# A two-layer decoder trunk: the start with the first two weight units in pieces and the squares on GpSimd

## What was changed

The first two units are loaded in three pieces each (columns of k = 0, 1; 2, 3; and 4 to 7), placed between the tiles of x, and the first 64 columns of vec come apart from the rest. ScalarE and VectorE split each piece as it comes (`first_split`), and TensorE waits piece by piece, with unit 0 and unit 1 taking turns from k = 0 on. GpSimd makes all eight squares, into a buffer sq_c with one place for each tile. VectorE adds four of them behind the last h_lo, one behind the split of half 4 and two behind the first copy of acc. The sum of all eight goes through one product per half of the columns, and these two products stand behind the first half of unit 2. The warm-up is 8 matmuls instead of 12.

```diff
--- before.py
+++ after.py
@@ -277,6 +277,8 @@
 
 
         raw_ready = [sem(f"raw_ready{i}") for i in range(4)]
+        first_in = [sem(f"first_in{i}") for i in range(4)]
+        first_hi, first_lo = sem("first_hi"), sem("first_lo")
         hi_ready = sem("hi_ready")
         lo_ready = sem("lo_ready")
         half_done = sem("half_done")
@@ -288,6 +290,7 @@
         evac = sem("evac")
         x_in = [sem(f"x_in{k}") for k in range(KD)]
         vec_in = sem("vec_in")
+        vec_rest_in = sem("vec_rest_in")
         const_in = sem("const_in")
         const_a = sem("const_a")
         const_c = sem("const_c")
@@ -389,13 +392,32 @@
                 sp_q.dma_start(raw[n % 4][:, 0:kt_ * P], src[u + 4 * i, :, :]
                                ).then_inc(raw_ready[n % 4], 16)
 
-            sp_q.dma_start(vec[:], dram["vec"]).then_inc(vec_in, 16)
+            def first_piece(u, ks, done):
+
+                w = slice(ks[0] * P, ks[1] * P)
+                sp_q.dma_start(raw[u][:, w], dram["w_in_ab"][u, :, w]).then_inc(done, 16)
+
+            def x_tile(k):
+
+                sp_q.dma_start(x[:, k, :], dram["xT"][:, k, :]).then_inc(x_in[k], 16)
+
+            first_piece(0, (0, 2), first_in[0])
+            sp_q.dma_start(vec[:, 0:V_CONVA], dram["vec"][:, 0:V_CONVA]).then_inc(vec_in, 16)
+            first_piece(1, (0, 2), first_in[1])
+            x_tile(1)
+            first_piece(0, (2, 4), first_in[2])
+            first_piece(1, (2, 4), first_in[3])
+            x_tile(2)
+            x_tile(3)
+            first_piece(0, (4, 8), raw_ready[0])
+            first_piece(1, (4, 8), raw_ready[1])
+            for k in range(4, KD):
+                x_tile(k)
+            sp_q.dma_start(vec[:, V_CONVA:NV], dram["vec"][:, V_CONVA:NV]).then_inc(vec_rest_in, 16)
             for name, units, kt_ in PHASES:
                 if name == "in_ab":
-                    for u in range(units):
+                    for u in range(2, units):
                         unit(name, u, 0)
-                        for k in {0: (1,), 1: range(2, KD)}.get(u, ()):
-                            sp_q.dma_start(x[:, k, :], dram["xT"][:, k, :]).then_inc(x_in[k], 16)
                         if u == 3:
                             sp_q.dma_start(ident[:], dram["c_ident"]).then_inc(const_in, 16)
                             sp_q.dma_start(st_a[:], dram["st_a"]).then_inc(const_in, 16)
@@ -432,11 +454,14 @@
 
         @block.tensor
         def _(pe):
-            def half(m, off, out, moving, kt_base, start, stop, tile_waits=None, ks=None, signal=1, ts=(0, 1), done=None):
+            def half(m, off, out, moving, kt_base, start, stop, tile_waits=None, ks=None, signal=1, ts=(0, 1), done=None,
+                     split_done=None):
 
                 n, half_, _, kts = half_of(m + off if isinstance(off, int) else m)
                 slot = slot_of(n) if isinstance(off, int) else n % 2
-                if ks is None or 0 in ks:
+                if split_done is not None:
+                    pe.wait_ge(*split_done)
+                elif ks is None or 0 in ks:
                     pe.wait_ge(lo_ready, m + 1 + off)
                 for k in ks or range(kts):
                     wc = slice(half_at(slot, half_) + k * P, half_at(slot, half_) + (k + 1) * P)
@@ -479,12 +504,11 @@
 
                 m = 2 * UNIT0[name]
                 if norm == 0:
-                    for k, u in [(0, 0), (1, 0), (0, 1), (1, 1)] + [(k, u) for k in range(2, 8) for u in range(2)]:
-                        e = k // 4
+                    for k, u in [(k, u) for k in range(8) for u in range(2)]:
+                        e, piece = k // 4, min(k // 2, 2)
                         half(m + 2 * u + e, 0, u, h, 4 * e, e == 0, e == 1, tile_ready(0) if u == 0 else None,
-                             ks=[k % 4], signal={(0, 3): 1, (0, 7): 1, (1, 7): 2}.get((u, k), 0))
-                    for t in range(2):
-                        stats(0, t)
+                             ks=[k % 4], signal={(0, 3): 1, (0, 7): 1, (1, 7): 2}.get((u, k), 0),
+                             split_done=(first_lo, 2 * piece + u + 1) if piece < 2 else (lo_ready, 2 * u + 2))
                     return
                 pre = norm // 2
                 if pre == 2:
@@ -537,8 +561,11 @@
 
                 i = (norm + 1) // 2
                 pe.wait_ge(sq_added, AD0[i] + KD - 1 + (KD - 3 if norm % 4 == 1 and t else 0))
+                if norm == 0:
+                    pe.matmul(A[t][:, 0:H], ones[:], S[2][:, cols(t)], start=True, stop=True).then_inc(stat_done, 1)
+                    return
                 pe.matmul(A[t][:, 0:H], ones[:], S[2][:, cols(t)], start=True, stop=False)
-                if t == 0 and norm:
+                if t == 0:
                     pe.wait_ge(sq_cols, i)
                 else:
                     pe.wait_ge(sq_ready, SQ0[i + 1])
@@ -637,7 +664,7 @@
                 extra.setdefault(17 + 2 * s, []).append(lambda s=s: probs_transposed(s))
                 extra.setdefault(18 + 2 * s, []).append(lambda s=s: attention_out(s))
             pe.wait_ge(set_up, 3)
-            keep_warm(12)
+            keep_warm(8)
             first_pair("in_ab", 0)
             pe.wait_ge(const_in, 48)
             for u in range(2, 18):
@@ -645,6 +672,9 @@
                 for e in range(2):
                     m = 2 * u + e
                     half(m, 0, u % 2, h, 4 * e, e == 0, e == 1)
+                    if m == 4:
+                        stats(0, 0)
+                        stats(0, 1)
                     for f in extra.get(m, []):
                         f()
 
@@ -924,18 +954,25 @@
             act.preload_act_table_set("natural_log_exp_and_others")
             act.wait_ge(set_up, 3)
             act.wait_ge(vec_in, 16)
+
+            def first_split(i):
+
+                piece, u = divmod(i, 2)
+                act.wait_ge(first_in[i] if piece < 2 else raw_ready[u], 16)
+                w = slice(2 * piece * P, (2 * piece + (2, 2, 4)[piece]) * P)
+                to = half_at(0, piece // 2)
+                to = slice(to + 2 * (piece % 2) * P, to + (2 * (piece % 2) + (2, 2, 4)[piece]) * P)
+                i_ = act.copy(w_hi[u][:, to], raw[u][:, w])
+                i_.then_inc(*((first_hi, 1) if piece < 2 else (hi_ready, 2)))
+
             for k in range(KD):
                 act.wait_ge(x_in[k], 16)
                 c = gain_col(MIX_PRE, 0) + k
                 act.activation(h_hi[:, k, :], x[:, k, :], ACT.Copy, scale=vec[:, c:c + 1]).then_inc(h_hi_ready, 1)
-                if k < 2:
-                    split(2 * k, 0)
-                    split(2 * k + 1, 0)
-                if k == 7:
-                    split(4, 0)
-                for s in {0: (), 1: (), 2: (0, 1)}.get(k, (k - 1, k) if k == 7 else (k - 1,)):
-                    buffer_free(0, s)
-                    act.activation(S[s % 2][:], x[:, s, :], ACT.Square).then_inc(sq_ready, 1)
+                for i in {0: (0, 1), 1: (2, 3), 3: (4, 5)}.get(k, ()):
+                    first_split(i)
+            split(4, 0)
+            act.wait_ge(vec_rest_in, 16)
 
 
             def exps(s):
@@ -1385,21 +1422,30 @@
             def square_added(k):
 
                 dve.wait_ge(sq_ready, k + 1)
-                if k == 1:
-                    dve.tensor_tensor(S[2][:], S[0][:], S[1][:], ALU.add).then_inc(sq_added, 2)
-                else:
-                    dve.wait_ge(sq_added, k)
-                    dve.tensor_tensor(S[2][:], S[2][:], S[k % 2][:], ALU.add).then_inc(sq_added, 1)
+                if k > 1:
+                    dve.wait_ge(sq_added, k - 1)
+                dve.tensor_tensor(S[2][:], sq_c[:, 0, :] if k == 1 else S[2][:], sq_c[:, k, :], ALU.add
+                                  ).then_inc(sq_added, 1)
+
+            def first_split(i):
+
+                piece, u = divmod(i, 2)
+                dve.wait_ge(*((first_hi, i + 1) if piece < 2 else (hi_ready, 2 * u + 2)))
+                w = slice(2 * piece * P, (2 * piece + (2, 2, 4)[piece]) * P)
+                to = half_at(0, piece // 2)
+                to = slice(to + 2 * (piece % 2) * P, to + (2 * (piece % 2) + (2, 2, 4)[piece]) * P)
+                i_ = dve.tensor_tensor(w_lo[u][:, to], raw[u][:, w], w_hi[u][:, to], ALU.subtract)
+                i_.then_inc(*((first_lo, 1) if piece < 2 else (lo_ready, 2)))
 
             dve.wait_ge(vec_in, 16)
             for k in range(KD):
                 h_lo_tile(0, k, gain_col(MIX_PRE, 0))
-                if k < 2:
-                    split(2 * k, 0)
-                    split(2 * k + 1, 0)
-                if k >= 2:
-                    square_added(k - 1)
+                for i in {0: (0, 1), 1: (2, 3), 3: (4, 5)}.get(k, ()):
+                    first_split(i)
+            for k in range(1, 5):
+                square_added(k)
             split(4, 0)
+            square_added(5)
 
             def first_pair(name, outs):
 
@@ -1407,9 +1453,12 @@
                 for u, out in enumerate(outs):
```

(12 more changed lines are left out.)

## The computation

```
def rms_norm(x, g):
    y = x * rsqrt(mean(x * x, axis=-1) + EPS) * g

def run_trunk(x, ...):                      # 512 prompt tokens + 8 x 4 sample tokens, D_MODEL = 1024
    h = rms_norm(x, norm_mix_pre[0])
    h, gb, gc, q, k, v = split(h @ w_in_ab) # the first product: 1024 x 2304
    ...                                     # conv + window attention, output product, ConvFFN,
    ...                                     # HGRN2 layer, output product, ConvFFN
```

## The kernel as it stood

| | before |
|---|---|
| median of 3 runs | 1335.91 us (1335.89 to 1336.49) |
| span of the profiled execution | 1333.3 us |
| PE (TensorE matmul) busy | 1313.6 us (99%) |
| DVE (VectorE) busy | 801.9 us (60%) |
| ACT (ScalarE) busy | 596.3 us (45%) |
| POOL (GpSimd) busy | 182.7 us (14%) |
| chain of work that ended last | PE 92%, DVE 4%, ACT 2%, issue 1% |

### Its profile

How to read it: one execution, slowest core, us unless ns; L and a number is a source line. 1 busy time by engine, 2 the same in 40 slices (tenths; PEclk the granted TensorE clock), 3 DMA queues, 4 the chain that set the end, 5 groups by cost and what they waited for, 6 DMA issues and landing times.

```text
span 1333.3 us, 32755 instructions
## 1 busy us (share of the span) xinstructions
PE 1313.6 (99%) x13052; PEld 1281.7 (96%) x13052; DVE 801.9 (60%) x1458; ACT 596.3 (45%) x1207; POOL 182.7 (14%) x319
## 2 busy tenths in 40 slices
PE   9999999999999999999999999999999999999997
PEld 9988999999999999997999999989999999999996
DVE  6476576655565632238988888868565566552224
ACT  5367355333333322237666666646433333332231
POOL 0111121111111100000211111111111111120000
PEclk9999999999999999999999999999999999999999
DMA  8312231323232322222332233332133222332211
GB/s 292 116 48 64 88 88 59 88 89 94 80 93 79 124 87 87 81 64 86 105 108 96 96 97 102 106 114 65 49 94 94 85 88 79 100 122 87 88 42 68
DMA packets 39686, 123.24 MB, mean 92 GB/s; under 512 B 4232, under 2 KB 12168, under 8 KB 39496
## 3 DMA queue, kind: packets, MB, share of 16 engines
q1 hardware_dynamic: 35400, 111.92, 26.9%
q10 hardware_dynamic: 4048, 10.00, 2.2%
q0 software_dynamic: 176, 0.44, 0.1%
HBM read 113.78 MB, written 8.57 MB: 92 GB/s over the span
## 4 chain that ended last, share of the span: by engine, by line
PE 92%; DVE 4%; ACT 2%; issue 1%; DMA 0%; POOL 0%; DVEq 0%; ACTq 0%; SPq 0%
PE acc L449 85%; PE aux L753 1%; PE aux L781 1%; PE aux L606 0%; PE aux L737 0%; PE aux L776 0%; DVE w_lo L1360 0%; DVE x L1582 0%; DVE mix L1577 0%; PE aux L789 0%; PE aux L527 0%; DVE h_lo L1369 0%; PE aux L628 0%; PE aux L618 0%; DMA raw<-in_w_in_ab 0%
## 5 line engine op out<-in xcount | busy, mean ns | idle before, releaser
L1360 DVE TENSOR_TENSOR w_lo<-raw,w_hi 128x512 fp32r<-128x512 f32 (+1 forms) x372 | 310.2, 837 | 324.9 <-ACT w_hi L874 324.7
L449 PE MATMUL acc<-h_hi,w_hi 128*128 128x272 f32 x2208 | 474.5, 292 | 3.0 <-DVE h_lo L1369 2.5
L449 PE MATMUL acc<-h_hi,w_lo 128*128 128x272 f32 x2208 | 464.7, 288 | 0.0
L449 PE MATMUL acc<-h_lo,w_hi 128*128 128x272 f32 x2208 | 463.2, 288 | 0.0
L449 PEld LDWEIGHTS acc<-h_hi,w_hi 128*128 128x128 f32 x2208 | 349.5, 188 | 15.4 <-issue 7.6
L874 ACT CAST w_hi<-raw 128x512 fp32r<-128x512 f32 (+1 forms) x372 | 236.3, 642 | 270.1 <-PE acc L449 264.8
L449 PEld LDWEIGHTS acc<-h_lo,w_hi 128*128 128x128 f32 x2208 | 349.9, 189 | 0.2
L449 PEld LDWEIGHTS acc<-h_hi,w_lo 128*128 128x128 f32 x2208 | 347.9, 189 | 0.0
L449 PE MATMUL acc<-g_hi,w_hi 128*128 128x272 f32 x704 | 153.1, 288 | 0.0
L449 PE MATMUL acc<-g_hi,w_lo 128*128 128x272 f32 x704 | 153.0, 289 | 0.0
L449 PE MATMUL acc<-g_lo,w_hi 128*128 128x272 f32 x704 | 152.3, 288 | 0.0
(11 more groups left out here) (254 smaller groups left out, 1335.1 us busy)
## 6 DMA issues: line engine op xcount, KB each, us to landing
raw<-in_w_up SPq DMA_DIRECT2D x88, 512.0 KB, 3.6
raw<-in_w_down SPq DMA_DIRECT2D x32, 704.0 KB, 4.1
raw<-in_w_in_c SPq DMA_DIRECT2D x32, 512.0 KB, 3.7
raw<-in_w_in_ab SPq DMA_DIRECT2D x18, 512.0 KB, 3.9
raw<-in_w_out_ab SPq DMA_DIRECT2D x8, 512.0 KB, 3.7
S<-in_state ACTq DMA_DIRECT2D x8, 512.0 KB, 3.7
o_ss<-Snew ACTq DMA_DIRECT2D x8, 512.0 KB, 2.6
raw<-in_w_out_c SPq DMA_DIRECT2D x8, 512.0 KB, 3.6
```

Of the source, the lines that this page charges most:

```text
L449: mm = pe.matmul(acc[out][:, t, 0:H], w[slot][:, wc], mv[:, kk_, t * H:(t + 1) * H], start=start and k == 0 and q == 0, stop=stop and k == ...
L1360: dve.tensor_tensor(w_lo[slot][:, to], raw[n % 4][:, cols], w_hi[slot][:, to], ALU.subtract).then_inc(lo_ready, 1)
```

## On the chip

Run time stayed within half a per cent, up by 0.40%.

The changed kernel took 1341.91 us (median of 5 runs, 1340.73 to 1342.65), the kernel before 1336.49 us beside it (1335.89 to 1338.28): ratio 1.0040, 95% interval 1.0029 to 1.0051. It is slower by about 5.4 us. The profiled execution of after took 1341.92 us, with a span of 1339.9 us.

A forecast was written before the change was run, and what follows sets the result against it. The prediction took TensorE to bound the kernel, in the first 22 us and behind; gains of 1.8 (earlier pair) and 0.9 (statistic) less 0.3 (copy wait) and 0.4 (slip) made 2.0 us, giving 1334.0 us, range 1333.1 to 1335.5.

The forecast's parts named there:

- about 12.4 us of work behind 5.05 us, ending near 17.5, just in time: VectorE's work before unit 2: about 12.4 us starting behind 5.05 us, finishing near 17.5 us, in time for TensorE.
- the other case: Before unit 2, GpSimd's squares slow VectorE's 12.4 us to 18.6; unit 2 starts at 24.3 us, total 1339 us; slower: 0.05.
- I expect the granted clock to stay 1.00: TensorE's clock at the start: stays 1.00 although the shorter warm-up ends near 5.0 us.
- Unit 2 waits for the first of two copies by 0.3 us: TensorE at unit 2's start: waits for the first copy of acc, costing 0.3 us.
- 0.4 us of slip: Allowance for VectorE finishing late before unit 2: 0.4 us taken off the gain.
- The later tiles and pieces come ahead of need: First two units: one k costs TensorE 1.5 us, VectorE at most 0.78 plus 0.74, so later inputs cause no wait.
- the pair 1.8 us sooner: Matmuls of the first two units end at 18.3 instead of 20.12 us, gaining 1.8 us.
- Four products of 0.46 us become two: Statistic on TensorE: two products of 0.46 us instead of four, gaining 0.9 us.

## Review

### Why the prediction was wrong

The prediction was 1334.0 us, 2 us faster, at most 1335.5; the changed kernel took 1341.91 us against 1336.49, 5.4 us slower.

**Main cause: GpSimd's squares hold VectorE.** The prediction gave VectorE "about 12.4 us of work behind 5.05 us, ending near 17.5, just in time", out of durations with GpSimd quiet. It had the other case as the strongest way to the other side, VectorE slowed by half and 1339 us, and gave slower a chance of 0.05. That step failed. Where one of GpSimd's products x * x (1.1 us alone) ran beside a two-input instruction of VectorE, the two engines took turns, whole instructions at a time: a subtraction of 512 columns went from 0.65 to 1.58 us and an h_lo from 0.78 to 1.61. Over the eight h_lo and six splits that is 5.1 us (14.2 against 9.1 us with the squares on ScalarE). The sixth split (w_lo of a piece) ended at 16.1 us and the h_lo of k = 4 at 17.7, TensorE stood idle for 2.8 us before k = 4, and unit 2 started at 25.70 us instead of 21.95. Moving the squares alone, with everything else of the kernel before in place, took 1341.03 against 1335.79 us, as much as the whole change loses. Putting the squares back on ScalarE in the changed kernel removed the holds, but only 2 of the 5.4 us (1339.23 against 1335.79 us): the change has losses of its own besides, told below, which the holds had in part covered, so the parts don't add up. In size the other case of the prediction was right by and large: 5.1 us on top of 9.1 is more than half, and it had unit 2 at 24.3 us; the clock, which it left out, cost about the 1.4 us between that and 25.70.

**"I expect the granted clock to stay 1.00" was wrong.** It was 0.50 from 18.9 to 22.2 us. With five filler products in the idle stretch it stayed up, and the pair's last 48 matmuls took 6.26 instead of 7.78 us; only 0.85 us of that reached unit 2, and the median didn't move clearly (1341.35 us). In the changed kernel the fall is a consequence of the holds, and not a cause of its own. With the squares on ScalarE and 8 warm-up products the pair ran at half pace until 10.6 us in the profiled execution; with 12 it ran at full pace, and then fell in unit 2 behind a wait of 2.3 us, and the median was the same (1339.23 and 1339.42 us). The Trainium skill, "TensorE: Matmul & The Clock Gate", Part 1, puts it as "the default state is throttled, and activity releases the throttle"; the traces agree in that each fall here came behind idle time; not each idle stretch brought one (1.4 us before k = 2 in the changed kernel, for one, did not).

**"Unit 2 waits for the first of two copies by 0.3 us", with 0.4 us of slip, was too little.** Even with GpSimd quiet (squares on ScalarE), TensorE waited 1.65 us for the copy of acc (2.3 us with the warm-up of 12), since five additions and a split, begun only behind the last h_lo, stood ahead of it in VectorE's queue. With six additions back among the h_lo the copy waited for TensorE instead, unit 2 started at 20.53 us, and the median fell from 1339.42 to 1337.87 us. The prediction had counted the work on VectorE, but not that the additions were moved from gaps of the queue to its end, and not the gaps: with GpSimd quiet VectorE did 13.1 us of work up to that copy and waited another 3.3 us for h_hi in between, so the copy started at 21.5 and not at 17.5 us. (The same instructions at the prediction's own prices, 0.78 us for an h_lo, 0.37 and 0.65 for the splits and 0.72 for each of the five additions, give an estimate of 13.3 us; its 12.4 is short by about one addition.)

**"The later tiles and pieces come ahead of need", and the pair 1.8 us sooner, was wrong.** The first matmul came 0.4 us sooner in the changed kernel (6.62 us against 7.06) and at best 0.7 us sooner. But tile 1 of x, behind two pieces and a part of vec in the queue, landed at 6.66 us, and TensorE waited for k = 1 (0.7 us with the squares on ScalarE and the warm-up of 12); and with GpSimd quiet and the additions in their old place it waited another 0.8 us before k = 4. The pair ended at 20.4 us there, against 20.12 before. None of the 1.8 us was there.

**"Four products of 0.46 us become two" held:** 0.92 us for both halves of the statistic, against 1.83. That is all that the change saves.

What stays open: with the squares on ScalarE, the warm-up of 12 and the additions among the h_lo, the first transpose of v, at 49.00 us before, comes 0.2 us sooner in the profiled execution (1335.84 us), but the median is 1.2 per mille above the kernel before (0.2 to 2.1). Most of the slower executions have a lower mean granted clock (0.996 against 0.997 to 0.998), but no trace of one shows where. The source of the 1.7 us that the changed kernel loses behind 54 us isn't known either; with its squares on ScalarE it is still 1.5 us, and with the squares alone moved in the kernel before 0.4 us, so most of it goes with the other parts of the change.

### What to carry to other kernels

Work that goes to an idle GpSimd isn't free where VectorE is near the critical path: if both run two-input instructions on SBUF, add their times up as if they were one engine's (here a round of both took 0.2 us less than that sum). When VectorE feeds TensorE, look at what stands ahead of the next needed instruction in its queue, and not at its total; additions that nobody waits for belong into its gaps. And an idle stretch of TensorE should be priced above its length, as the matmuls behind it can run at half clock (here 1.5 us behind 2.8 us of idle time).

### What the runs showed of the hardware

- Two-input instructions of GpSimd and VectorE on SBUF alternate whole: a VectorE instruction that starts beside a square waits up to 0.9 us for it. One-input copies of GpSimd (0.64 us alone, 0.93 on average beside VectorE) hold VectorE too, by 1.8 us over the same 14 instructions instead of 5.1.
- The granted clock fell behind idle stretches of 2.8 us (changed kernel), of 2.3 us (squares on ScalarE, warm-up of 12), and of 0.6 and 1.1 us close together (squares alone on GpSimd). It didn't fall at the start of the profiled kernel before, whose waits there were 0.3 us each, nor behind single waits of 1.4 us (changed kernel, before k = 2), of 1.3 and 1.4 us (squares alone on GpSimd, at 16 and 19 us) and of 1.7 us (the idle stretch partly filled).
- A half pace can be missing from the clock's rows: with the squares on ScalarE, matmuls came 0.225 us apart from 6.4 to 10.6 us, while those rows read 1.00. In such a stretch the spacing of the matmuls is the surer sign.
